# A hybrid attention and state-space layer on eight cores: the chunk kernels of the state model are summed in PSUM and copied by ScalarE, and the gate rows move

### What does this kernel compute?

```python
bu = jnp.einsum("gnc,bsgc->bsgn", b_bar, ug)          # 32 groups, 64 complex states, 16 channels
a = jnp.broadcast_to(lam_bar, bu.shape)
_, xs = lax.associative_scan(_ssm_combine, (a, bu), reverse=reverse, axis=1)   # forward and backward
...
y = u.astype(jnp.float32) * p["d_skip"].astype(jnp.float32)
for sfx, xs in (("f", xs_f), ("b", xs_b)):
    cm = lax.complex(p["c_re_" + sfx].astype(jnp.float32), p["c_im_" + sfx].astype(jnp.float32))
    y = y + jnp.einsum("gcn,bsgn->bsgc", cm, xs).real.reshape(b, n, SSM_WIDTH)
...
val, gate = jnp.split(jax.nn.gelu(y) @ w_glu, 2, axis=-1)
...
a_l = latent_attention(q_l, k_l, v_l, k_c, v_c) @ p["w_o_attn"]
x = x + g1 * merge_branches(a_l, s_l, gl, p["w_out"])
x = x + g2 * conv_ffn(modulate(rmsnorm(x, p["norm2_g"]), sh2, sc2), p)
```

### What does the change do?

The chunk kernel is now laid in PSUM as it is to leave: the backward part, the forward part and the skip term (one more matmul of the identity with a table `skip`, made once) are accumulated there, and one ScalarE copy (`kernel_copy`) takes the place of VectorE's four operations of `chunk_kernels`. For that copy ScalarE waits until the products are done. `kernels_of_chunks(b+1)` stands between the two `turn_u`. The back rotation in VectorE uses 6 operations for 8, and the states 2 for 4. The gate rows are made without GpSimd, by a broadcast stationary operand against the identity; both are made before the last outputs. `wo` 0 is ahead of the last outputs and `wo` 1 behind them, where one set of gate rows was; the second set was behind `wout`.

```diff
--- before.py
+++ after.py
@@ -122,6 +122,7 @@
 T_BANK = 6
+GROW2_BANK = (2, 5)
 X1_BANK = (0, 1, 2, 5)
@@ -249,7 +250,6 @@
         r8 = small("r8", [P, 32])
-        dmask = small("dmask", [P, GC])
         stv = small("stv", [P, NT + 1])
@@ -344,7 +344,7 @@
         TTm = [at(f"TTm{i}", kb, [P, GB, P]) for i, kb in enumerate((138, 189.375))]
-        SBD = [at(f"SBD{i}", 150.1875 + 0.625 * i, [P, 2, PB, 2, WIN]) for i in range(2)]
+        SBD = at("SBD", 150.1875, [P, 2, 2, PB, 2, WIN])
         decay_ = [at(f"decay{i}", kb, [P, 2, PB, NK]) for i, kb in enumerate((76.25, 12))]
@@ -353,13 +353,13 @@
         seen = at("seen", 206.5, [NK, 2])
+        skip = at("skip", 206.53125, [P, NB, GC])
         yturn = at("yturn", 205.375, [P, L, 32])
...
-        grow = at("grow", 146, [ROWS, D])
+        grow = at("grow", 63.25, [ROWS, D])
         grow2, rest2 = at("grow2", 150, [2 * OWN, D // 2]), at("rest2", 152, [2 * OWN, D // 2])
-        gdiag = at("gdiag", 63.25, [P, KD, P])
         junk2 = at("junk2", 158, [ROWS, D])
@@ -404,7 +404,7 @@
         gate_read, wo_read, sgl_ready, s_raw = sems("gate_read wo_read sgl_ready s_raw")
-        gdiag_ready, grow_mm, grow_ready = sems("gdiag_ready grow_mm grow_ready")
+        grow_mm, grow_ready = sems("grow_mm grow_ready")
         k_sq, k_read, v_copy, sq_used, k_ready = sems(
@@ -662,21 +662,6 @@
-            def gate_diag(r):
-                col = (16, 40)[r]
-                sh = [P, KD, P]
-                pool.tensor_tensor(gdiag[:, :, :], ident[:, None, :].to_broadcast(sh),
-                                   modb[:, col:col + KD, 0, None].to_broadcast(sh), ALU.mult).then_inc(gdiag_ready, 1)
-            pool.wait_ge(t_mm, NB)
-            pool.wait_ge(u_T, 4 * NB)
-            pool.wait_ge(gain2_ready, 1)
-            gate_diag(0)
-            pool.wait_ge(grow_mm, 1)
-            gate_diag(1)
@@ -874,6 +859,12 @@
+            def kernel_copy(b):
+                act.wait_ge(t_mm, b + 1)
+                if b:
+                    act.wait_ge(kf_out, 16 * b)
+                act.activation(Kf[:, :], bank[T_BANK][:, 0:15 * GC], ACT.Copy).then_inc(kf_ready, 1)
             def decays(b):
@@ -904,6 +895,7 @@
             decays(0)
+            kernel_copy(0)
             group_order(1)
@@ -911,6 +903,7 @@
                 chunks_of_u(b + 1, 1)
+                kernel_copy(b + 1)
                 if b + 2 < NB:
@@ -918,14 +911,9 @@
-            def gate_rows(r):
-                act.wait_ge(grow_mm, r + 1)
-                if r == 0:
-                    act.activation(grow[:, :], ps[0:ROWS, 3:5, :].rearrange("p a n -> p (a n)"), ACT.Copy).then_inc(grow_ready, 1)
-                else:
-                    for half in range(2):
-                        act.activation(grow2[OWN * half:OWN * half + OWN, :], bank[3 + half][0:OWN, :], ACT.Copy).then_inc(grow_ready, 1)
+            act.wait_ge(u_T, 4 * NB)
+            act.wait_ge(grow_mm, 1)
+            act.activation(grow[:, :], ps[0:ROWS, 3:5, :].rearrange("p a n -> p (a n)"), ACT.Copy).then_inc(grow_ready, 1)
@@ -951,7 +939,10 @@
                 if p == 0:
-                    gate_rows(0)
+                    act.wait_ge(y_mm, NB)
+                    act.wait_ge(own_done, rank("wo", 0) + 1)
+                    for half in range(2):
+                        act.activation(grow2[OWN * half:OWN * half + OWN, :], bank[GROW2_BANK[half]][0:OWN, :], ACT.Copy).then_inc(grow_ready, 1)
                 if p == 3:
@@ -968,7 +959,6 @@
             act.activation(h2T_hi[:, 2:4, :], h2T[:, 6:8, :], ACT.Copy).then_inc(h2_hi, 1)
-            gate_rows(1)
@@ -1038,9 +1028,11 @@
             V_.wait_ge(consts_ready, 1)
-            ch.step(V_.tensor_reduce(dmask[:, :], ident[:, :].rearrange("p (g c) -> p c g", c=GC), AX.X, ALU.add))
+            ch.step(V_.tensor_reduce(skip[:, 0], ident[:, :].rearrange("p (g c) -> p c g", c=GC), AX.X, ALU.add))
             V_.tensor_reduce(msel[:, :], ident[:, :].rearrange("p (g c) -> p c g", c=32)[:, 0:2, :], AX.X, ALU.add).then_inc(msel_ready, 1)
             V_.wait_ge(vec_in, 16)
+            for b in range(NB - 1, -1, -1):
+                ch.step(ts(skip[:, b], skip[:, 0], VEC[:, V_DSKIP + b:V_DSKIP + b + 1]))
             dm = lambda v: v.rearrange("p (d m) -> p d m", d=2)
@@ -1355,8 +1347,8 @@
             for r in range(2):
-                ch(V_.memset(SBD[r][0:64, :, :, 1, :], 0.0))
-                ch(V_.memset(SBD[r][64:128, :, :, 0, :], 0.0))
+                ch(V_.memset(SBD[0:64, r, :, :, 1, :], 0.0))
+                ch(V_.memset(SBD[64:128, r, :, :, 0, :], 0.0))
             ch(V_.memset(Yall[:, :, :, :], 0.0))
@@ -1365,20 +1357,6 @@
                 V_.transpose(yturn[:, :, :], bank[Y_BANK[b]][:, 0:2 * P].rearrange("p (g j c) -> p j g c", g=2, j=L)).then_inc(y_turned, 1)
-            def chunk_kernels(b):
-                V_.wait_ge(t_mm, b + 1)
-                if b:
-                    V_.wait_ge(kf_out, 16 * b)
-                f, bk = bank[T_BANK][:, 0:P], bank[T_BANK][:, P:2 * P]
-                ch(V_.tensor_copy(Kf[:, 0:P], bk))
-                ch(V_.tensor_copy(Kf[:, P:], f[:, GC:]))
-                ch.wait()
-                ch.step(tt(Kf[:, P - GC:P], f[:, 0:GC], Kf[:, P - GC:P], ALU.add))
-                stt_(Kf[:, P - GC:P], dmask[:, :], VEC[:, V_DSKIP + b:V_DSKIP + b + 1], Kf[:, P - GC:P],
-                     ALU.mult, ALU.add).then_inc(kf_ready, 1)
@@ -1398,10 +1376,6 @@
                     turn_outputs(b - 1)
-                if b == 0:
-                    chunk_kernels(0)
-                elif b + 1 < NB:
-                    chunk_kernels(b + 1)
                 V_.wait_ge(v_read, 2 * b + 2)
@@ -1412,23 +1386,20 @@
                 ch.wait()
-                if b == 0:
-                    chunk_kernels(1)
                 if b:
...
                     at_ = slice(PRE - 1, NK - 1) if d == 0 else slice(NK - 2, PRE - 2, -1)
-                    wr, wi, c_, s_ = (v[:, :, at_] for v in (W[:, 0, d], W[:, 1, d], ec[:, d], es[:, d]))
-                    for r, (x1_, y1_) in enumerate(((wr, wi), (wi, wr))):
-                        k = slice(WIN * r, WIN * r + WIN)
-                        ch(tt(tmpA[:, d, :, k], x1_, c_, ALU.mult))
-                        ch(tt(tmpB[:, d, :, k], y1_, s_, ALU.mult))
+                    w_, c_, s_ = W[:, :, d, :, at_], ec[:, d, :, at_], es[:, d, :, at_]
+                    ta, tb = (v[:, d, :, 0:2 * WIN].rearrange("p m (r k) -> p r m k", r=2) for v in (tmpA, tmpB))
+                    ch(tt(ta, w_, c_[:, None].to_broadcast([P, 2, PB, WIN]), ALU.mult))
+                    ch(tt(tb[:, 0], w_[:, 1], s_, ALU.mult))
+                    ch(stt_(tb[:, 1], w_[:, 0], -1.0, s_, ALU.mult, ALU.mult))
                 ch.wait()
-                for r, op in enumerate((ALU.add, ALU.subtract)):
-                    k = slice(WIN * r, WIN * r + WIN)
-                    for g2 in range(2):
-                        half = slice(64 * g2, 64 * g2 + 64)
-                        tt(SBD[r][half, :, :, g2, :], tmpA[half, :, :, k], tmpB[half, :, :, k], op).then_inc(state_ready, 1)
+                for g2 in range(2):
+                    half = slice(64 * g2, 64 * g2 + 64)
+                    ta, tb = (v[half, :, :, 0:2 * WIN].rearrange("p d m (r k) -> p r d m k", r=2) for v in (tmpA, tmpB))
+                    tt(SBD[half, :, :, :, g2, :], ta, tb, ALU.add).then_inc(state_ready, 2)
                 V_.wait_ge(state_ready, 4 * b + 4)
@@ -1440,14 +1411,16 @@
-            for p in range(2):
+            def gated(p):
                 cols = slice(512 * p, 512 * p + 512)
...
                 tt(gates[:, cols], own_bank("wo", p)[0:ROWS, :], gates[:, cols], ALU.mult).then_inc(wo_read, 1)
+            gated(0)
             turn_outputs(NB - 1)
...
             own_outputs(slice(NB - 1, NB))
+            gated(1)
@@ -1460,7 +1433,6 @@
             V_.tensor_copy(row_scale[:, :], row_mask[:, :]).then_inc(scale_ready, 1)
-            V_.wait_ge(grow_ready, 1)
             V_.tensor_copy(h2T[:, :, ROWS:ROWS + 1], modb[:, 24:32, 0, None]).then_inc(h2_ready, 1)
@@ -1473,6 +1445,7 @@
+            V_.wait_ge(grow_ready, 1)
             for p in range(4):
@@ -1758,7 +1731,7 @@
                         for m in range(PB):
-                            pe.matmul(bank[Y_BANK[b]][32 * m:32 * m + WIN, P * g2:P * g2 + P], SBD[r][:, d, m, g2, :],
+                            pe.matmul(bank[Y_BANK[b]][32 * m:32 * m + WIN, P * g2:P * g2 + P], SBD[:, r, d, m, g2, :],
                                       CP_[b][:, r, d, m, GC * (1 - d):GC * (1 - d) + P], start=i == 0, stop=False)
@@ -1789,11 +1762,15 @@
                     pe.wait_ge(kf_ready, b)
+                out_ = bank[T_BANK]
                 for m in range(PB):
-                    for d in range(2):
-                        c0 = GC * d
-                        ins = product(bank[T_BANK][32 * m:32 * m + 32, P * d:P * d + P],
```

(34 more changed lines are left out.)

### What did one profiled run look like?

The page is one execution under the profiler, slowest core; times in us unless marked ns, Lnnn a source line. Parts: engine busy times, 40 slices in busy tenths (PEclk is TensorE's granted clock), DMA queues, the critical chain, the costliest instruction groups (busy, mean ns, idle before and its releaser), DMA issues.

```text
span 426.8 us, 6669 instructions; the slowest of 8 cores (421.8 to 426.8 us)
## 1 busy us (share of the span) xinstructions
PE 368.8 (86%) x2491; PEld 244.3 (57%) x2491; DVE 296.0 (69%) x706; ACT 182.5 (43%) x388; POOL 57.1 (13%) x54
## 2 busy tenths in 40 slices
PE   5048899999999999908986999599897999999995
PEld 1036567654464456606675888353565788888731
DVE  6879399997918999994665869973244666666411
ACT  3566190430115541725566763122241766666410
POOL 1010000000000008999900001010000000000000
PEclk9999679999999999978999999899996999999999
DMA  8999999999855095202200366899999999999200
GB/s 233 308 358 284 344 333 337 321 332 337 250 174 200 1 299 193 99 1 77 72 2 13 76 157 160 270 326 343 337 347 346 341 336 329 328 341 348 94 2 25
DMA packets 22836, 96.81 MB, mean 227 GB/s; under 512 B 3569, under 2 KB 9553, under 8 KB 12820
## 3 DMA queue, kind: packets, MB, share of 16 engines
q1 hardware_dynamic: 21860, 94.68, 68.3%
q10 hardware_dynamic: 944, 1.70, 1.0%
HBM read 94.05 MB, written 2.33 MB: 226 GB/s over the span
## 4 chain that ended last, share of the span: by engine, by line
PE 41%; DVE 12%; ACT 3%; issue 3%; DVEq 0%; ACTq 0%
PE ps L1533 25%; PE ps L1921 5%; DVE CP L1018 3%; PE ps L1711 2%; PE ps L1902 2%; PE ps L1761 2%; PE ps L1702 1%; PE ps L1820 1%; DVE W L1413 1%; DVE btmp L1018 1%; DVE W L1018 1%; PE ps L1847 1%; PE ps L1720 1%; PE ps L1780 1%; PE ps L1806 1%
## 5 line engine op out<-in xcount | busy, mean ns | idle before, releaser
L1026 DVE SCALAR_TENSOR_TENSOR cv<-ps,VEC,cv 128x64 f32<-128x64 f32 x88 | 22.9, 281 | 33.7 <-ACT cv L989 32.1
L1533 PE MATMUL ps<-ring,h2T 128*67 128x256 f32 x176 | 43.3, 391 | 0.3 <-DVE ring_lo L474 0.3
L1533 PE MATMUL ps<-ring,xnT 128*128 128x512 f32 x96 | 41.5, 592 | 0.0
L1144 DVE SCALAR_TENSOR_TENSOR ring<-ring,c_row 128x1024 f32<-128x1024 f32 x32 | 38.6, 1224 | 2.6 <-DMA ring<-in_panels 1.8
L1533 PE MATMUL ps<-ring,hoT 128*66 128x256 f32 (+1 forms) x160 | 33.2, 368 | 0.0
L1533 PE MATMUL ps<-up_hi,h2T_hi 128*67 128x256 f32 x88 | 29.3, 333 | 2.9 <-DVE ring_lo L474 2.9
L1533 PEld LDWEIGHTS ps<-ring,xnT 128*128 128x128 f32 x96 | 18.2, 190 | 22.1 <-issue 22.0
L1533 PEld LDWEIGHTS ps<-ring,h2T 128*67 128x67 f32 x176 | 23.6, 143 | 11.3 <-issue 1.2
L1533 PEld LDWEIGHTS ps<-ring,hoT 128*66 128x66 f32 x160 | 22.1, 138 | 11.4 <-issue 0.9
L1631 PE MATMUL ps<-kvw,xnT 128*128 128x288 f32 x96 | 26.1, 438 | 1.6 <-DVE xnT L1023 1.6
L474 DVE TENSOR_TENSOR ring_lo<-ring,up_hi 128x1024 fp32r<-128x1024 f32 x22 | 26.6, 1218 | 0.0
(11 more groups left out here) (275 smaller groups left out, 768.9 us busy)
## 6 DMA issues: line engine op xcount, KB each, us to landing
ring<-in_panels SPq DMA_DIRECT2D x78, 1024.0 KB, 17.2
xall<-in_x SPq DMA_DIRECT2D x1, 2048.0 KB, 13.5
TTm<-kf_scratch SPq DMA_DIRECT2D x32, 64.0 KB, 2.4
u_scratch<-ust ACTq DMA_DIRECT2D x6, 256.0 KB, 8.7
ring<-in_panels SPq DMA_DIRECT2D x2, 768.0 KB, 11.0
ustage<-u_scratch SPq DMA_DIRECT2D x8, 192.0 KB, 3.9
ring<-in_panels SPq DMA_DIRECT2D x2, 576.0 KB, 8.3
xall<-in_ctx SPq DMA_DIRECT2D x1, 1024.0 KB, 17.1
```

The costliest lines, as they stand in the source:

```text
L1026: return V_.scalar_tensor_tensor(out=o_, in0=x_, scalar=s, in1=y_, op0=op0, op1=op1)
L1144: ins = V_.scalar_tensor_tensor(out=w[:, i, :] if last else vjunk[:, :], in0=w[:, i, :], scalar=1.0, in1=c_[:, :], op0=ALU.mult, op1=ALU.m ...
L1533: ins = pe.matmul(out_, w_, x_, start=(first and i == 0), stop=(last and i == len(wx) - 1))
```

### What were the times without the change?

| | |
|---|---|
| time, median of 3 runs | 428.79 us (428.1 to 429.59) |
| profiled execution: own time | 428.65 us |
| profiled execution: span of the slowest core | 426.8 us (cores 421.8 to 426.8) |
| granted TensorE clock, cores | 0.958 to 0.98 |
| busy: PE / DVE / ACT / POOL | 368.8 / 296.0 / 182.5 / 57.1 us |
| DMA | 96.81 MB, mean 227 GB/s |

### What did the forecast say?

VectorE's waits were taken to bound 250.24 to 282.27 us, ScalarE and TensorE the stretch ahead, TensorE the MLP. The sum was 428.8 - 3.2 (VectorE) + 3.1 (ScalarE's delay) - 0.3 (end) = 428.4 us, range 425.5 to 430.6.

### Faster or slower?

The edit cost 1.6% of the run time.

| | before | after |
|---|---|---|
| time, median | 428.45 us (427.75 to 429.59) | 435.61 us (435.0 to 436.16) |
| profiled execution: own time | 428.65 us | 436.16 us |
| span of the slowest core | 426.8 us | 434.4 us |
| busy: PE / DVE / ACT / POOL | 368.8 / 296.0 / 182.5 / 57.1 us | 373.9 / 292.1 / 184.2 / 53.4 us |

The change makes the kernel slower by the ratio 1.0164 (95% interval 1.0134 to 1.0194), about 7.0 us.

What follows compares the result with a forecast made beforehand.

Steps and rivals of the forecast that it cites:

- ScalarE's wait: Ahead of block 1's tokens: waiting for the chunk kernel and copying it brings the first outputs about 3 to 3.8 us later.
- The input maps: Block 1's input maps, which ScalarE would also hold up after its late token grouping; no separate size given.
- The longer chunk kernels on TensorE: In the blocks: five matmuls for four, becoming the limit only in the strongest slower case; no term in the sum.
- the way to slower: ScalarE's wait costs the full 3.8 us and TensorE's longer chunk kernels limit the blocks: 430.2 us; slower had chance 0.26.
- VectorE's saving: 250.24 to 282.27 us: two chunk kernels of 0.85 us go, states and products lose 0.5 us in three blocks; 3.2 us.
- The end: Behind the last outputs: wo 1 (3.5 us) replaces gate rows (1.96 us), the second set behind wout goes; 0.3 us less.
- the MLP only shifts: The MLP is bound by TensorE and only moves in time, with no term in the sum.

### Why was the prediction wrong?

The prediction was 428.4 us, no change, with a range of 425.5 to 430.6 us; measured were 435.61 us. The main cause of the slower time is one wait: ScalarE, which works through its program in order, was made to wait for the first chunk kernel before it groups the next block's tokens, and TensorE has no other work than those tokens. With the copy put behind the grouping and all else of the change kept, the ratio fell from 1.0164 to 1.0066, 4.2 us of the 7; with that wait alone added to the kernel before, it rose to 1.0087, 3.7 us. The second cause is the chunk kernel itself, which is longer on TensorE: alone it cost 2.6 us.

Point by point (times of the marks are medians of eight cores, from VectorE's first product):

- ScalarE's wait, said to group the tokens about 2.85 us later (a wait and a copy) and to bring the first turn of outputs 3 to 3.8 us later. The first step was right: the tokens came 2.9 us later on every core. The turn came 7.5 us later (29.0 for 21.5 us). Two steps failed. One is that the delay was taken as a shift alone. The gap of 2.7 us that it opens in TensorE's work is followed, on the slowest core, by a granted clock of 0.57 and 0.86 in windows of 3 us, where the kernel before had 1.00, and the same chunk kernel took 4.80 us there for 3.38; a second fall, to 0.78 and 0.65, made the input products 4.51 us long for 2.79. Each fall costs about 1.6 us; four cores have two, four have one. With the wait alone added, 1.56 us of waiting became 3.2 us of time, the other 1.6 us being two pieces of TensorE's work at the lower clock. The Trainium skill, "TensorE: Matmul & The Clock Gate", Part 1, says that "the default state is throttled, and activity releases the throttle"; on the slowest core the windows agree, low behind a stretch with 0.28 us of matmuls in 3 us and at 1.00 in the same place once TensorE was busy for 2.49 us of it. On three of the eight cores the clock stayed at 1.00 behind that same gap and fell behind the next one.
- The input maps, which the prediction said ScalarE would also hold up, were given less than 1 us in that sum. TensorE waits 2.1 us for them on every core, and its input products begin 2.0 us later than the late tokens explain. This is the other step that failed: the chunk kernel now stands between the two turns of the tokens, and ScalarE waits for the second turn (4.59 us on the slowest core) before it comes to the maps. With the copy put behind the grouping TensorE still waited 2.1 us for them, and no longer once both turns were put ahead of the chunk kernel as well; the time stayed the same within the intervals (1.0057 for 1.0066), as a wait between the two turns came instead.
- The longer chunk kernels on TensorE, named only in the way to slower, and there as a limit of the later blocks. They are a cost of their own ahead of the first turn: 3.33 us for 2.39 us a block, at full clock, in a stretch where everything waits for TensorE. Alone they made the kernel 2.6 us slower (1.006, interval 1.0035 to 1.0084) and the first turn 2.2 us later, and they are most of the 2.7 us that are left there when the copy is moved. The step that failed: five matmuls for four were seen, but priced at nothing in the sum. A piece of 16 columns and the identity product of the skip term each bring a weight load of their own; the identity product alone takes 0.33 us of the chain.
- VectorE's saving, put at 3.2 us. Between the first and the last turn 2.0 us came back (32.9 for 34.9 us). Not all of the stretch was VectorE's in the kernel before: 4.0 us of that chain, 270.50 to 274.51 us, are TensorE's outputs. The two chunk kernels did leave VectorE, but in the second block it now waits for TensorE: that turn follows the first by 11.8 us, 12.0 before. The states take 0.67 for 1.04 us and the products ahead of them 0.95 for 1.01 us, 0.4 us a block for the 0.5 assumed. Alone, the merged states gave 0.9982 (0.9962 to 1.0003).
- The end, put at 0.3 us less: wo 1 in the place of one set of gate rows costs 1.6 us, and this was in the sum; that the second set of gate rows behind wout gives 1.9 us back was wrong. Its matmuls ran while VectorE added up the last part of x1, and that path takes 2.0 us with or without them. Alone this part put the row scale 1.6 us later and the time 0.9 us up (1.0022, interval 1.0003 to 1.004). The profile before named these matmuls in the chain of waits; a chain shows one path, not the one right beside it.
- That the MLP only shifts was right: the row scale ahead of it comes 7.1 us later, and the time grew by about as much, 7.0 us.

Against the terms of the prediction, the measured ones are 7.5 for 3.1, -2.0 for -3.2 and 1.6 for -0.3 us: all three were off the same way, so nothing cancelled.

The four parts measured alone are 0.87, 0.60, 0.22 and -0.18%, together 1.51%, for 1.64% measured, but their intervals are too wide for this to show that nothing is missing. The marks are sharper: at the first turn the wait alone (3.2 us) and the longer chunk kernels alone (2.2 us) give 5.4 of the 7.5 us. The other 2.1 us come only when the parts are together: TensorE's wait for the maps, and with it the second fall of the clock on four cores. The changed kernel with its copy where it is and both token turns ahead of the chunk kernel would show how much of that the chunk kernel's new place makes; it was not run.

### What carries over to other kernels?

A copy moved from a busy engine to an idle one carries its wait along: look at what the idle engine issues next, and put the copy behind whatever feeds the bottleneck. A stage in which two engines alternate should be costed on both; time taken off one is worth it only until the other sets the turn, and small extra matmuls count there. Price a gap on TensorE at more than its length, since the work behind it may run at the lower clock: not on every core, but the slowest core sets the time. Costs measured one by one need not add up, where one change moves the wait that another one lengthens.

### What did the runs show of the hardware?

- A gap of 2.46 us on TensorE, opened by a wait of 1.56 us (and followed by one of 0.85 us), was followed by a granted clock of 0.77 and 0.66 in the next two windows of 3 us on the slowest core, and cost about as much again (1.6 us). The clock fell there on all eight cores.
- Whether the clock falls behind a gap differs between cores that run the same program to the same step: behind a gap of 2.7 us it fell on five of eight, behind the next one of 2.1 us on seven of eight, and behind a gap of 2.1 us with the copy moved on two of eight. It even fell behind one of 1.45 us on two of eight (copy moved, both turns first) and behind one of 1.20 us on one of eight (PSUM sum alone).
- Adding the skip term by a product of the identity with a 16-column operand takes 0.33 us in the chain for 16 columns of output, about a third of the 0.94 us by which the chunk kernel grew; VectorE's one copy of 240 columns from PSUM took 0.41 us where its four operations took 0.85 us in the chain.
- VectorE's adds at 64 partitions of 160 elements take 0.67 us for two, those of 80 elements 1.04 us for four, so the same elements in half the instructions saved 0.37 us. Six products for eight, of 40 and 80 elements, saved 0.06 us.
